# Recurrence gate products on two row halves of the array, and fixed homes for sixteen weight units

**Profile.** How to read it: one execution, slowest core, us unless ns; L and a number is a source line. 1 busy time by engine, 2 the same in 40 slices (tenths; PEclk the granted TensorE clock), 3 DMA queues, 4 the chain that set the end, 5 groups by cost and what they waited for, 6 DMA issues and landing times.

```text
span 449.9 us, 5793 instructions; the slowest of 8 cores (444.4 to 449.9 us)
## 1 busy us (share of the span) xinstructions
PE 415.9 (92%) x2123; PEld 303.8 (68%) x2123; DVE 344.8 (77%) x611; ACT 231.0 (51%) x322; POOL 6.7 (1%) x26
## 2 busy tenths in 40 slices
PE   7799999999999999989999999789869999998863
PEld 5687889999997886545555555344437888876642
DVE  3798777999888659999869478744275898778755
ACT  3665044464087965434243435421259877677661
POOL 5000000000000000000000000000000000000000
PEclk9999999999999999989999999999997999999997
DMA  7998498145354079995999999795896999999931
GB/s 209 326 333 264 111 262 268 47 105 142 107 139 142 28 187 324 345 341 152 231 302 314 267 303 308 232 286 176 247 329 228 306 321 330 333 329 314 339 150 47
DMA packets 30270, 107.12 MB, mean 238 GB/s; under 512 B 3361, under 2 KB 4257, under 8 KB 30242
## 3 DMA queue, kind: packets, MB, share of 16 engines
q1 hardware_dynamic: 30242, 106.76, 76.6%
HBM read 106.22 MB, written 0.52 MB: 237 GB/s over the span
## 4 chain that ended last, share of the span: by engine, by line
PE 57%; DMA 20%; DVE 15%; ACT 3%; issue 3%; SPq 0%; DVEq 0%; ACTq 0%
PE PS L941 13%; PE PS L1075 11%; PE PS L1058 9%; DMA MP<-mod_rest 8%; DMA RAWU<-units 7%; PE PS L860 6%; PE PS L1296 4%; DVE CACC L1506 4%; DMA WM<-mod 4%; PE PS L963 3%; DMA XT<-x_turned 2%; PE PS L998 2%; PE PS L975 2%; DVE PBS L1630 2%; PE PS L1128 1%
## 5 line engine op out<-in xcount | busy, mean ns | idle before, releaser
L1075 PE MATMUL PS<-RAWU,OWNH 128*128 128x512 f32 x128 | 61.1, 609 | 0.0
L365 DVE TENSOR_TENSOR LOU<-RAWU,HIU 128x1024 fp32r<-128x1024 f32 x37 | 44.6, 1221 | 6.4 <-ACT HIU L359 6.2
L1331 DVE CUSTOM_DVE_ANT_0 MP<-MP,CROW,COLS 128x1024 f32<-128x1024 f32 x24 | 30.5, 1282 | 21.3 <-DMA MP<-mod_rest 21.2
L359 ACT ACTIVATE HIU<-RAWU 128x1024 fp32r<-128x1024 f32 x37 | 38.6, 1055 | 11.5 <-DMA RAWU<-units 11.5
L1075 PEld LDWEIGHTS PS<-RAWU,OWNH 128*128 128x128 f32 x128 | 22.9, 194 | 21.3 <-issue 20.8
L748 ACT ACTIVATE PT<-PS 128x512 f32<-128x512 f32 x28 | 15.7, 591 | 41.0 <-PE PS L1128 41.0
L1506 DVE SCALAR_TENSOR_TENSOR CACC<-CVI,COLS,CACC 128x128 f32<-128x128 f32 x120 | 32.3, 345 | 0.0
L860 PE MATMUL PS<-HH,HIU 128*128 128x512 f32 x64 | 25.9, 405 | 2.7 <-DVE HL L1368 2.7
L365 DVE TENSOR_TENSOR LOX<-RAWX,HIU 128x1024 fp32r<-128x1024 f32 x15 | 18.3, 1223 | 10.0 <-ACT HIU L359 9.9
L860 PE MATMUL PS<-HL,HIU 128*128 128x512 f32 x64 | 25.3, 395 | 0.0
L860 PE MATMUL PS<-HH,LOU 128*128 128x512 f32 x64 | 25.3, 395 | 0.0
(11 more groups left out here) (295 smaller groups left out, 902.8 us busy)
## 6 DMA issues: line engine op xcount, KB each, us to landing
RAWU<-units SPq DMA_DIRECT2D x119, 512.0 KB, 10.5
MP<-mod_rest SPq DMA_DIRECT2D x24, 512.0 KB, 9.7
RAWX<-units SPq DMA_DIRECT2D x21, 512.0 KB, 10.5
WM<-mod SPq DMA_DIRECT2D x16, 512.0 KB, 9.4
XT<-x_turned SPq DMA_DIRECT2D x8, 512.0 KB, 15.8
RAWU<-mod_rest SPq DMA_DIRECT2D x8, 512.0 KB, 7.1
BM<-b_merge SPq DMA_DIRECT2D x3, 512.0 KB, 7.6
WAX<-w_ax SPq DMA_DIRECT2D x4, 128.0 KB, 6.5
```

Of the source, the lines that this page charges most:

```text
L359: act.activation(high_half(name), raw(name), ACT.Copy).then_inc(s["w_hi"], 1)
L365: dve.tensor_tensor(low_half(name), raw(name), high_half(name).bitcast(F32), ALU.subtract).then_inc(s["w_lo"], 1)
L1075: last = pe.matmul(out, h[:, k, :], w[:, i, :], start=(k == 0), stop=(k == nk - 1))
L1331: return dve.tensor_tensor_reduce(w, w, CROW[:], 1.0, bias, ALU.mult, ALU.add, out)
```

**Starting point.**

| | before |
|---|---|
| time, median of 3 runs | 453.95 us |
| profiled execution: time, span of the slowest core | 451.91 us, 449.9 us |
| TensorE busy | 415.9 us (92%) |
| VectorE busy | 344.8 us (77%) |
| ScalarE busy | 231.0 us (51%) |
| DMA, mean over the span | 238 GB/s |
| 170 to 192 us: TensorE, VectorE busy; DMA share, rate | 22.00, 21.83 us; 1.00, 334 GB/s |
| 286 to 319 us: TensorE, VectorE busy; DMA share, rate | 28.64, 14.85 us; 0.73, 219 GB/s |
| 319 to 339 us: TensorE busy; DMA share, rate | 15.65 us; 0.99, 322 GB/s |
| 393 to 437 us: TensorE busy; DMA share, rate | 37.58 us; 0.89, 295 GB/s |
| VectorE waiting for the modulation rows (MP) | 21.2 us, 10 times, longest 5.7 us |
| longest pieces of the chain that ended last | loads of weight units, 14.35 us from 393.94 and 15.09 us from 412.88 |

**Reference program.**

```python
def rglru_block(ux, ug, w_conv, b_conv, w_a, b_a, w_x, b_x, lam, w_o):
    bsz, s = ux.shape[0], ux.shape[1]
    xr = causal_depthwise_conv(ux, w_conv, b_conv)
    xh = xr.reshape(bsz, s, LRU_HEADS, LRU_BLOCK)
    r = jax.nn.sigmoid(jnp.einsum('bshi,hij->bshj', xh, w_a).reshape(bsz, s, LRU_DIM) + b_a)
    i = jax.nn.sigmoid(jnp.einsum('bshi,hij->bshj', xh, w_x).reshape(bsz, s, LRU_DIM) + b_x)
    log_a = -LRU_C * r.astype(jnp.float32) * jax.nn.softplus(-lam.astype(jnp.float32))
    a = jnp.exp(log_a)
    bterm = jnp.sqrt(-jnp.expm1(2.0 * log_a)) * (i * xr).astype(jnp.float32)
    ...
    _, h = lax.associative_scan(combine, (a, bterm), axis=1)
    y = h.astype(ux.dtype) * jax.nn.gelu(ug)
    return y @ w_o

def reference(x, c, ...):
    ...
        mod = (c @ w_mod[l] + b_mod[l])[:, None, :]
        sh1, sc1, g1, sh2, sc2, g2 = jnp.split(mod, 6, axis=-1)
        h = rms_norm(x, norm_mix[l]) * (1.0 + sc1) + sh1
        u = h @ w_in[l]
        u_conv, u_q, u_kv, u_gate, u_lx, u_lg = jnp.split(u, IN_SPLITS, axis=-1)
        y_conv = conformer_conv(u_conv, ...)
        y_nsa = nsa_mixer(q, k_c, v_c, k_s, v_s, k_w, v_w, u_gate, ...)
        y_lru = rglru_block(u_lx, u_lg, ...)
        gm_conv, gm_nsa, gm_lru = jnp.split(jax.nn.sigmoid(h @ w_merge[l] + b_merge[l]), N_BRANCH, axis=-1)
        merged = gm_conv * y_conv + gm_nsa * y_nsa + gm_lru * y_lru
        x = x + g1 * (merged @ w_out[l])
        h2 = rms_norm(x, norm_ffn[l]) * (1.0 + sc2) + sh2
        a, b = jnp.split(h2 @ w_ffn_in[l], 2, axis=-1)
        x = x + g2 * ((jax.nn.silu(a) * b) @ w_ffn_out[l])
    return rms_norm(x, final_norm)
```

**Modification.** The gate weights of one channel group become one 128x128 array: head b has its 64 rows, r and i weights side by side, in crossed order for the second head. One call now makes r and i of both heads for half of the sequence by two products of 64 rows, one on rows 0 to 63 and one on rows 64 to 127. Each PSUM bank then holds r of one head beside i of the same head, so a call is evicted by four activations over 64x512. The i bias columns are crossed to match. The eight calls stand where the eight calls stood.

Sixteen units (the convolution inputs g and a, lg and q) no longer go through the ring: each has a home of its own in kilobytes 0 to 64, loaded once "vw" has been used and the own rows are copied. Two more raw slots (A) join the ring at kilobyte 100 after "vw", and two (B) at kilobyte 128 after the recurrence is done; both leave it at the feed-forward part, where high halves take their room. The first load of the merge bias moves behind eight gate units and waits for "a3".

```diff
@@ -108,17 +108,22 @@
 KTOT = NW + 2 * WP
 
 
-def slots(units, n, extra, extra_first, lent=()):
+NRA, NRB = 2, 2
+FIRST_A = NRL + NRLX
+
+
+EARLY = ["g0", "g1", "a0", "a1", "g2", "g3", "a2", "a3"] + [f"lg{k}" for k in QK] + [f"q{k}" for k in QK]
+EARLY_AT = dict(zip(EARLY, (4, 5, 9, 10, 11, 12, 14, 15, 6, 7, 8, 13, 0, 1, 2, 3)))
+
+
+def slots(units, n, joins, leaves):
 
     slot, before, count, last = {}, {}, {}, {}
     ring = list(range(n))
     for u in units:
-        if lent and u == AT["ks"]:
-            ring = [i for i in ring if i not in lent]
-        if u == AT["fi00"]:
-            more = list(range(n, n + extra))
-            ring = list(lent) + ring
-            ring = more + ring if extra_first else ring + more
+        ring = [i for i in ring if i not in leaves.get(UNITS[u], ())]
+        front, back = joins.get(UNITS[u], ((), ()))
+        ring = list(front) + ring + list(back)
         i = ring.pop(0)
         ring.append(i)
         slot[u] = i
@@ -129,8 +134,11 @@
     return slot, before, count
 
 
-RAW_SLOT, RAW_BEFORE, RAW_COUNT = slots(range(len(UNITS)), NRL, NRLX, True)
-HI_SLOT, HI_BEFORE, _ = slots(SPLIT, NHI, NHIX, False, (2, 3, 4, 5))
+A_SLOTS, B_SLOTS = range(FIRST_A, FIRST_A + NRA), range(FIRST_A + NRA, FIRST_A + NRA + NRB)
+RAW_SLOT, RAW_BEFORE, RAW_COUNT = slots([u for u, name in enumerate(UNITS) if name not in EARLY], NRL,
+                                        {"gate_lru00": (A_SLOTS, B_SLOTS), "fi00": (range(NRL, NRL + NRLX), ())},
+                                        {"fi00": (*A_SLOTS, *B_SLOTS)})
+HI_SLOT, HI_BEFORE, _ = slots(SPLIT, NHI, {"fi00": ((2, 3, 4, 5), range(NHI, NHI + NHIX))}, {"ks": (2, 3, 4, 5)})
 
 
 MOD_REST = (("sc2", 4), ("sh2", 3), ("g1", 2), ("g2", 5))
@@ -152,7 +160,7 @@
     bmerge_d = dram("b_merge", [3, D])
     fnorm_d = dram("final_norm", [D])
     w2_d = dram("w_c2", [P, 2 * HD])
-    wax_d = dram("w_ax", [CC, P, 2 * P])
+    wax_d = dram("w_ax", [P, CC * P])
     out_d = dram("out", [P, D], "ExternalOutput")
 
     ctx = ExitStack()
...
@@ -174,6 +182,10 @@
         RAWU = at("RAWU", [P, NRL, UW], F32, 64.125)
         LOU = at("LOU", [P, NRL, UW], F32R, 64.125)
         HIU = at("HIU", [P, NHI, UW], F32R, 100.125)
+
+        RAWE = at("RAWE", [P, len(EARLY), UW], F32, 0)
+        RAWA = at("RAWA", [P, NRA, UW], F32, 100.125)
+        RAWB = at("RAWB", [P, NRB, UW], F32, 128.125)
 
         RAWX = at("RAWX", [P, NRLX, UW], F32, 176)
         LOX = at("LOX", [P, NRLX, UW], F32R, 176)
@@ -267,8 +279,7 @@
         ONES = at("ONES", [P, P], F32, CO + 3.625)
         WG = at("WG", [P, KT, 3 * HEADS], F32, 169.1875)
         BETA = at("BETA", [P, 10], F32, CO + 4.125)
-        WAXES = [at("WAX0", [P, 2, 2, P], F32, 199.4375), at("WAX2", [P, 2, 2, P], F32, 108.125)]
-        WAX = [WAXES[c // 2][:, c % 2] for c in range(CC)]
+        WAX = at("WAX", [P, CC, P], F32, 199.4375)
 
         def col(name, i=0, n=1):
             a = COL[name][0] + i
...
@@ -303,10 +314,9 @@
         s = {n: sem(n) for n in names}
         raw_loaded = [sem(f"raw_loaded{i}") for i in range(NRL + NRLX)]
 
-        x_loaded = [sem(f"x_loaded{i}") for i in range(KT)]
-        wm_loaded = [sem(f"wm_loaded{i}") for i in range(4)]
+        x_loaded = [sem(f"x_then_early_loaded{i}") for i in range(KT)]
+        wm_loaded = [sem(f"wm_then_more_loaded{i}") for i in range(4)]
         mp_loaded = [sem(f"mp_loaded{i}") for i in range(NMP)]
-        wax_loaded = [sem(f"wax_loaded{i}") for i in range(2)]
 
         class Chain:
 
@@ -327,7 +337,10 @@
         def slot_free(eng, name, before):
 
             u = AT[name]
-            if u in before:
+            if name in EARLY:
+                eng.wait_ge(*unit_used("vw"))
+                eng.wait_ge(s["own_ready"], 1)
+            elif u in before:
                 last = UNITS[before[u]]
                 if last.startswith("mod"):
                     eng.wait_ge(s["mp_used"], KT * int(last[3]) + int(last[4]) + 1)
@@ -335,9 +348,21 @@
                     eng.wait_ge(*unit_used(last))
             elif u >= AT["fi00"]:
                 eng.wait_ge(*unit_used("out_nsa11"))
+            elif before is RAW_BEFORE and RAW_SLOT[u] in A_SLOTS:
+                eng.wait_ge(*unit_used("vw"))
+            elif before is RAW_BEFORE and RAW_SLOT[u] in B_SLOTS:
+                eng.wait_ge(s["lru_done"], CC)
+            if before is HI_BEFORE and u >= AT["fi10"]:
+                eng.wait_ge(*unit_used("wo13"))
 
         def raw(name):
+            if name in EARLY:
+                return RAWE[:, EARLY_AT[name], :]
             i = RAW_SLOT[AT[name]]
+            if i in B_SLOTS:
+                return RAWB[:, i - B_SLOTS[0], :]
+            if i in A_SLOTS:
+                return RAWA[:, i - A_SLOTS[0], :]
             return RAWU[:, i, :] if i < NRL else RAWX[:, i - NRL, :]
 
         def low_half(name):
@@ -348,9 +373,18 @@
             i = HI_SLOT[AT[name]]
             return HIU[:, i, :] if i < NHI else HIX[:, i - NHI, :]
 
+        def loaded(name):
+
+            if name in EARLY:
+                return x_loaded[EARLY.index(name) // 2], 16 + 32
+            i = RAW_SLOT[AT[name]]
+            if i >= FIRST_A:
+                return wm_loaded[i - FIRST_A], 16 * (2 * KT // NWM + RAW_COUNT[AT[name]])
+            return raw_loaded[i], 16 * RAW_COUNT[AT[name]]
+
         def wait_raw(eng, name):
 
-            eng.wait_ge(raw_loaded[RAW_SLOT[AT[name]]], 16 * RAW_COUNT[AT[name]])
+            eng.wait_ge(*loaded(name))
 
         def make_hi(act, name):
 
...
@@ -441,10 +475,7 @@
             def load_unit(name):
                 slot_free(sp, name, RAW_BEFORE)
                 src = modr_d[int(name[3]), int(name[4])] if name.startswith("mod") else units_d[PE_USED[AT[name]] - 1]
-                sp.dma_start(raw(name), src).then_inc(raw_loaded[RAW_SLOT[AT[name]]], 16)
-
-            def load_wax(c):
-                sp.dma_start(WAX[c].rearrange("p a b -> p (a b)"), wax_d[c]).then_inc(wax_loaded[c % 2], 16)
+                sp.dma_start(raw(name), src).then_inc(loaded(name)[0], 16)
 
             def load_mod_row(v, r):
                 n = KT * (v - 1) + r
@@ -459,8 +490,7 @@
                 if n:
                     sp.wait_ge(s["fill_used"], FILL_AT["gate", BRANCH[n - 1], 1] + 1)
                 else:
-                    sp.wait_ge(*unit_used("vw"))
-                    sp.wait_ge(s["own_ready"], 1)
+                    sp.wait_ge(*unit_used("a3"))
                 sp.dma_start(BM[:], bmerge_d[n].partition_broadcast(P)).then_inc(s["bm_loaded"], 16)
 
             for k in range(KT):
...
@@ -478,25 +508,20 @@
             load_unit("vc")
             sp.dma_start(W2[:].rearrange("p a b -> p (a b)"), w2_d).then_inc(s["w2_loaded"], 16)
 
-            load_wax(0)
-            load_wax(1)
-            for u in range(AT["mod00"], AT["q0"]):
+            sp.dma_start(WAX[:].rearrange("p a b -> p (a b)"), wax_d).then_inc(s["wax_loaded"], 16)
+            for u in range(AT["mod00"], AT["g0"]):
                 load_unit(UNITS[u])
-                if UNITS[u] == "w1k0":
-                    sp.wait_ge(*unit_used("lx3"))
-                    for i in range(2):
-                        sp.wait_ge(wax_loaded[i], 16)
-                    load_wax(2)
-                    load_wax(3)
-
+
+            for name in EARLY[0:12]:
+                load_unit(name)
             sp.wait_ge(s["vt_mm"], 2)
             sp.dma_start(WG[:].rearrange("p k n -> p (k n)"), wgate_d).then_inc(s["wg_loaded"], 16)
             for k in QK:
                 load_unit(f"q{k}")
-            load_b_merge(0)
             fill_units = UNITS[AT["gate_lru00"]:AT["out_nsa00"]]
             for name in fill_units[0:8]:
                 load_unit(name)
+            load_b_merge(0)
             for u in range(NST):
 
                 names = fill_units[4 * (u + 2):4 * (u + 3)] or [f"out_nsa{h}{k}" for h in range(2) for k in range(2)][:4 * (7 - u)]
...
@@ -612,20 +637,22 @@
                 act.activation(x, x, ACT.Identity, bias=BETA[:, 4 + n:5 + n]).then_inc(s["v_out"], 1)
 
 
-            def lru_r(c):
-                act.wait_ge(s["r_mm"], c + 1)
-                if c == 0:
+            def lru_ri(c, half):
+                act.wait_ge(s["ri_mm"], 2 * c + half + 1)
+                if c == half == 0:
                     act.wait_ge(s["halved"], 1)
-                act.activation(LXT[:, c, 0:S], PS[:, 6:8, :], ACT.Tanh, bias=col("lru_ba", c), scale=0.5).then_inc(s["r_out"], 1)
-
-            def lru_i(c):
-                act.wait_ge(s["i_mm"], c + 1)
-                if c >= 2:
+                cs = slice(half * HW, (half + 1) * HW)
+                for b in range(2):
+                    bs = slice(b * HD, (b + 1) * HD)
+                    act.activation(LXT[bs, c, cs], PS[bs, 6 + b, :], ACT.Tanh, bias=col("lru_ba", c)[bs], scale=0.5).then_inc(s["r_out"], 1)
+                if c >= 2 and half == 0:
                     act.wait_ge(s["lru_done"], c - 1)
```

(91 more changed lines are left out.)

**Effect.** Slower: a run takes 0.83% more time than it did.

The changed kernel takes 456.66 us (median of 20 runs), the kernel before, run beside it, 452.01 us. The ratio is 1.0083, 95% interval 1.0062 to 1.0104, which is 3.8 us. The profiled execution has spans of 445.7 to 453.1 us on the eight cores, against 444.4 to 449.9 before.

The account below looks back on a forecast made before the run. TensorE was taken to bound the kernel where the gates are computed, with DMA full from 170 us and feed-forward loads pacing the end. 453.95 - 2.5 (gate calls) - 2 (earlier loads) = 449.5 us, range 444.5 to 453.5.

Parts of the forecast that it names:

- The two row halves run together: At the gate calls: paired 64-row products run together, a call falls from 1.72 to 0.86 us, eight save 6.9 us.
- The price of an eviction: Gate evictions on ScalarE: 64x512 takes 0.62 us, four take 2.5 instead of 1.1 us per call, 11 us in all.
- That ScalarE would hide most of it, and 2.5 us would be gained: Up to the first attention step: ScalarE's added 11 us fall partly in its idle time; 2.5 us gained.
- Units behind vw come in time: Weight loads: twelve units wait for vw until about 142 us, but one loads in 1.6 us, so they come in time.
- 2 us from earlier gate units in the attention: In the attention: gate units arrive some 6 us ahead, thinning the queue where modulation rows wait; 2 us gained.
- The way to the slower side: Gate calls: no row-half concurrency, ScalarE's added evictions hold VectorE's recurrence chain; 3 to 4 us lost, 456.5 us, chance 0.13.

**Why the prediction was wrong.**

The forecast was 449.5 us in a range of 444.5 to 453.5, by two gains: 2.5 us from the gate calls and 2 us from earlier weight loads. The change made the kernel 0.8% slower (3.8 us), and neither gain came.

The main cause is ScalarE. Each gate call of the changed kernel is evicted by four activations over 64 rows x 512 columns at 0.685 us, 2.8 us a call, where one over 128x1024 took 1.1 us; 21.9 us replace 9.0. With the new products kept, but two activations over 128 rows in place of four over 64 (which mixes values), the kernel took 449.47 us, 0.9911 of before, and the time from the first gate product to the first attention row fell from 114.6 us to 108.85; before it was 112.42.

- **The two row halves run together.** Right in kind. A call was said to fall from 1.72 to 0.86 us and took 1.06; the projection behind it took 0.17 us more (11.36 to 11.53 in the chain of waits), so a call brings 0.49, and eight bring 3.9 us instead of 6.9. The halves were inferred from pairs of 64-row products at 0.24 us against 0.21 for one, and the 0.21 stands in no row; 60 products of 128 rows took 14.25 us in the kernel before, 0.24 each, which bears the inference out. With the two wide evictions 3.6 us of it (112.4 less 108.85) reached the attention.
- **The price of an eviction.** It was put at 0.62 us from a 128x1024 and a 128x316 activation and measured 0.685; the added time was put at 11 us and was 12.9. That halving the rows saves nothing was assumed and is right: 64x512 takes 0.685 us and 128x512 0.681 to 0.689. The Trainium skill bears on this with two pages. ScalarE: Activation LUTs, Rules for kernel authors, gives about 0.3 us an activation and 0.83 ns an element; as an estimate from that page of the Trainium skill, 512 elements of a row take 0.72 us and 1024 take 1.15, near the 0.685 and 1.117 here. TensorEngine Tiling (Array Packing), in the PSUM Bottleneck part of Performance Considerations, says that tiling speeds up TensorE "but not PSUM evacuation". The trace agrees with the Trainium skill there: the gate products fell from 15.1 to 9.0 us, and their evictions rose from 9.0 to 21.9.
- **That ScalarE would hide most of it, and 2.5 us would be gained.** This step failed: 2.2 us were lost on every core. The prediction had seen that ScalarE had but 2.9 us of slack ahead of the third channel group, and then counted the cost as partly idle time without following who waits. Three things wait behind the evictions. First, VectorE's scan of the second group has to end before it makes the low half of the weights of "vw", the projection of the window values; on core 1 the four evictions ended at 123.74 us, the low half came at 135 us, and TensorE, early by its shorter calls, waited 2.30 us, which swallowed what these calls had gained. Then the window values stood behind 2.8 us of evictions instead of 1.1, TensorE waited 2.7 us instead of 1.05, and on a core with its clock at 1.00 their turning came 1.6 us later than before. Last, VectorE's final scan stands behind the evictions of the last gate call, which came 1.2 us late and again held 2.8 us of them instead of 1.1; from there VectorE has 26 us of work without a gap up to the first attention row, and, counted from the first gate product, it started 2.3 us later than before. With the wide evictions TensorE's two waits were 0.67 and 1.12 us, and this last stretch of VectorE started 3.5 us earlier than before.
- **What wasn't thought of.** TensorE's granted clock. Behind the two gaps it was 0.84 to 0.85 over 21 us on four of eight cores, and eight products took 2.23 us instead of 1.43. This made the distance to the attention 116.8 instead of 114.6 us there. With products that nobody reads in the gaps it was 1.00 and 114.6 on all eight. How much of the 3.8 us in the time this is stays open: that kernel's ratio was 1.0072 (1.0035 to 1.0108).
- **Units behind vw come in time.** Right. With the homes alone (the new places and loads of the weight units, the old gate products and evictions) the convolution products started with no wait for a load, and the ratio was 0.9978 (0.9939 to 1.0017).
- **2 us from earlier gate units in the attention.** Not shown, and the step was weak. VectorE's waits for modulation rows went from 21.2 to 17.6 us between the slowest cores, but the least time from the first attention row to the first feed-forward product is 140.0 us in the kernel before, in the changed one and with the homes alone. On a core of the kernel before that takes these 140.0 us, TensorE is busy 126.4 of them and none of its waits is for a load, so earlier loads can only bring a slower core down to this floor. The homes alone didn't do that either: the median of the eight cores is 141.7 us with them and 141.8 before.
- **The way to the slower side** was put as no concurrency and ScalarE's cost together, 456.5 us. That this is close to the 456.66 measured is in part luck: the kernel before, run beside the changed one, took 452.01 us and not the 453.95 it was counted from, so 2.5 us of loss stand against 3.8. Its mechanism is half wrong: the concurrency is there, and ScalarE with the clock were enough. At a chance of 0.13 for slower it was held too unlikely.

**What to carry to other kernels.**

Products that were split into row halves here gave results on half the partitions, and an eviction's time went by its columns, not by its rows (0.685 us over 64x512, 0.681 to 0.689 over 128x512): count the evictions' columns after the split before you count TensorE's gain. A layout in which one eviction still covers 128 rows is the thing to look for; here it was tried only with mixed values, where it turned a loss of 2.2 us up to the attention into a gain of 3.6, and no run shows one that computes the right result. Where an engine gets longer work, don't ask how busy it is in the stretch, but follow each thing that it releases to the end; a gap that this opens on TensorE may cost again in clock, here 2.2 us behind gaps of 2.3 and 2.7. To judge a part of a kernel whose total varies, measure a distance between two events on one core: in the kernel before it repeated within 0.03 us over eight cores, where their spans varied by 5.5 us.

**What the runs showed of the hardware.**

- An activation from PSUM took 0.685 us over 64x512 and 0.681 to 0.689 over 128x512; one over 128x1024 took 1.117.
- Two float32 products of 64 rows x 512 columns on the two row halves took 1.06 us to the next group's start, and two of 128 rows 1.72; the 128-row products behind them took 0.17 us more. No run here tells where the missing 0.2 us of the half goes.
- After gaps of 2.3 and 2.7 us on TensorE the granted clock fell to 0.84 or 0.85 over 21 us on four cores of eight in one trace, with the same work on all; with the gaps filled, or at 0.67 and 1.12 us, it was 1.00 on all eight in that stretch.
